# Expert down product in a mixture-of-experts kernel: one fp32 product replaced by three fp32r products of split operands

**Trace summary.** The page is one execution under the profiler, slowest core; times in us unless marked ns, Lnnn a source line. Parts: engine busy times, 40 slices in busy tenths (PEclk is TensorE's granted clock), DMA queues, the critical chain, the costliest instruction groups (busy, mean ns, idle before and its releaser), DMA issues. The chain is left out here.

```text
span 1697.2 us, 29281 instructions
## 1 busy us (share of the span) xinstructions
PE 1501.9 (88%) x11102; PEld 1147.1 (68%) x11102; DVE 688.0 (41%) x1408; ACT 566.0 (33%) x1225; POOL 71.6 (4%) x94
## 2 busy tenths in 40 slices
PE   2799999999957988888898879989949999999967
PEld 2799999888746777777677667868824445445522
DVE  3423333111066567566666726445532111112125
ACT  6211111111135665665575543214411111111114
POOL 0000000000001100100100100000110000000012
PEclk9899999999967797998988988999959999999988
DMA  3311111332113254155136305524459999999956
GB/s 127 68 38 49 49 43 50 99 98 82 67 33 83 47 128 105 24 127 127 49 81 161 67 19 172 208 68 174 174 222 416 372 357 370 370 361 369 361 217 259
DMA packets 230998, 267.04 MB, mean 157 GB/s; under 512 B 147552, under 2 KB 193376, under 8 KB 217584
## 3 DMA queue, kind: packets, MB, share of 16 engines
q1 hardware_dynamic: 226288, 248.73, 44.4%
q0 software_dynamic: 4608, 16.78, 2.5%
HBM read 185.79 MB, written 79.69 MB: 156 GB/s over the span
## 5 line engine op out<-in xcount | busy, mean ns | idle before, releaser
L343 PE MATMUL proj_ps<-xh,wh 128*128 128x348 f32 (+1 forms) x736 | 256.1, 348 | 8.2 <-DVE wl L399 8.2
L343 PE MATMUL proj_ps<-xh,wl 128*128 128x348 f32 (+1 forms) x736 | 256.2, 348 | 0.0
L343 PE MATMUL proj_ps<-xl,wh 128*128 128x348 f32 (+1 forms) x736 | 256.0, 348 | 0.0
L1762 PE MATMUL hh_ps<-w_gu,xT 128*128 128x512 f32 x512 | 228.0, 599 | 3.2 <-DMA w_gu<-in_e_up 3.2
L1762 PEld LDWEIGHTS hh_ps<-w_gu,xT 128*128 128x128 f32 x512 | 96.3, 193 | 112.3 <-issue 108.6
L399 DVE TENSOR_TENSOR wl<-w_in_sb,wh 128x1024 fp32r<-128x1024 f32 x36 | 44.0, 1226 | 292.7 <-ACT wh L361 292.7
L343 PEld LDWEIGHTS proj_ps<-xh,wh 128*128 128x128 f32 x736 | 139.0, 189 | 19.8 <-DVE wl L399 8.6
L343 PEld LDWEIGHTS proj_ps<-xh,wl 128*128 128x128 f32 x736 | 139.1, 189 | 11.2
L343 PEld LDWEIGHTS proj_ps<-xl,wh 128*128 128x128 f32 x736 | 139.2, 189 | 10.8
L1779 PE MATMUL y_ps<-w_dn,hT 128*128 128x512 f32 x256 | 115.2, 593 | 1.2 <-DVE y L1903 1.2
L1893 DVE SCALAR_TENSOR_TENSOR sg_e<-sg_e,hh_ps 128x256 f32<-128x256 f32 x32 | 13.5, 421 | 193.7 <-ACT sg_e L1824 193.7
(11 more groups left out here) (323 smaller groups left out, 2541.1 us busy)
## 6 DMA issues: line engine op xcount, KB each, us to landing
w_gu<-in_e_gate SPq DMA_DIRECT2D x32, 1024.0 KB, 6.9
w_gu<-in_e_up SPq DMA_DIRECT2D x32, 1024.0 KB, 9.4
w_dn<-in_e_down SPq DMA_DIRECT2D x32, 1024.0 KB, 12.3
x_slots<-cT SPq DMA_DIRECT2D x48, 512.0 KB, 7.0
w_in_sb<-in_w_in SPq DMA_DIRECT2D x36, 512.0 KB, 3.9
xr<-x_slots SPq DMA_DIRECT2D x32, 512.0 KB, 13.4
y_rows<-y SPq DMA_DIRECT2D x32, 512.0 KB, 12.9
bias<-in_c_bias SPq DMA_DIRECT2D x8, 1088.0 KB, 5.8
```

Of the source, the lines that this page charges most:

```text
L343: last = pe.matmul(ps[:, u, g, 0:width], a[:, u, k], b[:, k, at:at + width], start=(k == 0 and a is wh and b is xh), stop=(k == KD - 1 and ...
L1762: last = pe.matmul(ps_h[:, u % 2].rearrange("p a f -> p (a f)"), xT[:, u % 2, k], w[:, u, :, k], start=(k == 0), stop=(k == KD - 1))
```

**Old kernel.**

- time, median of 3 runs: 1700.78 us (1697.24 to 1707.15)
- profiled execution: 1699.0 us, span 1697.2 us
- granted TensorE clock, mean: 0.927
- PE busy: 1501.9 us (88%)
- PEld busy: 1147.1 us (68%)
- DVE busy: 688.0 us (41%)
- ACT busy: 566.0 us (33%)
- experts' stage, first to last gate/up product: about 1270 to 1635 us of the span

**Task.**

```python
def expert_block(args):
    xblk, e = args                                        # xblk: 128 slots x 1024
    hmid = jax.nn.silu(xblk @ e_gate[e]) * (xblk @ e_up[e])   # 128 x 256
    return hmid @ e_down[e]                               # 128 x 1024

yb = lax.map(expert_block, (xb, block_expert)).reshape(cap, D)
y = jnp.zeros((N + 1, D), jnp.float32).at[slot_tok].add(yb.astype(jnp.float32) * slot_wt[:, None])
```

**Patch.** The fp32 down product (hidden values turned, 256 deep, by down weights) becomes three fp32r products that add up in the same PSUM bank: high hidden by high weights, high hidden by low weights, low hidden by high weights. ScalarE writes the turned hidden values rounded to fp32r and, behind that, the rounded down weights of the block in two copies of 128x1024. VectorE writes the two remainders, of the hidden values (128x256) and of the weights (128x2048), after it has copied out the output of the block before. TensorE's order stays; the down product waits for the remainders instead of the weights' DMA, and the hidden transposes wait in addition for the hidden remainder of the block before. Semaphores of the first stage are used again, from the values that they hold.

```diff
@@ -132,6 +132,7 @@
         "n_xa", "loaded", "squared", "scaled", "turned", "taken", "split", "own")
     GROUPS = 2
     PER = NB // GROUPS
+    t["norm_sems"] = (squared, 1 + (NB + 1) + GROUPS), (scaled, 1 + NB + 1), (turned, 2 + NB + 1)
     with ExitStack() as ctx:
         sb = lambda n, s, dt=F32: ctx.enter_context(nc.sbuf_tensor(n, s, dt))
         xall = t["cT"][:, 0:NB, 0:D]
@@ -1606,6 +1607,7 @@
     xg, yst = sems(*(f"e_xg{u}" for u in range(DEPTH_W))), sems("e_yst0", "e_yst1")
     tp, xt, mm, th, hm, ht, hc, dm, ye, own = sems(*(f"e_{k}" for k in "tp xt mm th hm ht hc dm ye own".split()))
     tld, tb, zs, spl, ix = sems("e_tld", "e_tb", "e_zs", "e_spl", "e_ix")
+    (wd_high, WD_HIGH), (wd_low, WD_LOW), (hid_low, HID_LOW) = t["norm_sems"]
     FK = F // P
     R2 = NB * TOPK
     tick = t["tick"]
@@ -1625,7 +1627,8 @@
         xr = [sb(f"xr{u}", [P, D]) for u in range(DEPTH_W)]
         xT = sb("xT", [P, 2, KD, P])
         sg, hmid = sb("sg_e", [P, 2, F]), sb("hmid", [P, 2, F])
-        hT = sb("hT", [P, 2, FK, P])
+        hT, hTl = sb("hT", [P, 2, FK, P], F32R), sb("hT_low", [P, 2, FK, P], F32R)
+        wdh, wdl = sb("wd_high", [P, 2, FK, D], F32R), sb("wd_low", [P, 2, FK, D], F32R)
         y = sb("y", [P, 2, D])
         ps_x = ctx.enter_context(nc.psum_tensor("x_ps", [P, KD, P], F32))
         ps_h = ctx.enter_context(nc.psum_tensor("hh_ps", [P, 2, 2, F], F32))
@@ -1765,27 +1768,30 @@
             def turn_hidden(n, u):
                 pe.wait_ge(hm, n + 3)
                 pe.wait_ge(hc, n + 1)
+                pe.wait_ge(hid_low, HID_LOW + n)
                 for k in range(FK):
                     last = pe.transpose(ps_t[:, k * P:(k + 1) * P], hmid[:, u % 2, k:F:FK], ident[:, :])
                 last.then_inc(ht, 1)
 
-            def down(n, u, i):
-                pe.wait_ge(wdn[u], i)
-                pe.wait_ge(hc, n + 2)
+            def down(n, u):
+                pe.wait_ge(wd_low, WD_LOW + n + 1)
+                pe.wait_ge(hid_low, HID_LOW + n + 1)
                 pe.wait_ge(ye, 2 * n + 1)
                 for hf in range(2):
                     c = slice(hf * 512, hf * 512 + 512)
                     for k in range(FK):
-                        last = pe.matmul(ps_y[:, c], hT[:, u % 2, k], wd[:, u, k, c], start=(k == 0), stop=(k == FK - 1))
+                        pe.matmul(ps_y[:, c], hT[:, u % 2, k], wdh[:, u % 2, k, c], start=(k == 0), stop=False)
+                        pe.matmul(ps_y[:, c], hT[:, u % 2, k], wdl[:, u % 2, k, c], start=False, stop=False)
+                        last = pe.matmul(ps_y[:, c], hTl[:, u % 2, k], wdh[:, u % 2, k, c], start=False, stop=(k == FK - 1))
                 last.then_inc(dm, 1)
 
 
             def step(n, u, rounds):
 
                 up(n, u, 32 * rounds[0])
-                if rounds[2] is not None:
-                    turn(n + 1, (u + 1) % DEPTH_W, 16 * rounds[2])
-                down(n - 1, (u - 1) % DEPTH_W, 16 * rounds[1])
+                if rounds[1] is not None:
+                    turn(n + 1, (u + 1) % DEPTH_W, 16 * rounds[1])
+                down(n - 1, (u - 1) % DEPTH_W)
                 turn_hidden(n, u)
 
             def run(lo, hi):
@@ -1797,10 +1803,10 @@
                 with pe.Fori(lo // DEPTH_W, last_turn) as i:
                     for u in range(1, DEPTH_W + 1):
                         n = i * DEPTH_W + u
-                        step(n, u % DEPTH_W, [i + 1 + (u + k) // DEPTH_W for k in (0, -1, 1)])
+                        step(n, u % DEPTH_W, [i + 1 + (u + k) // DEPTH_W for k in (0, 1)])
                 for n in range(last_turn * DEPTH_W + 1, hi):
-                    step(n, n % DEPTH_W, [turns(n), turns(n - 1), turns(n + 1) if n + 1 < hi else None])
-                down(hi - 1, (hi - 1) % DEPTH_W, 16 * turns(hi - 1))
+                    step(n, n % DEPTH_W, [turns(n), turns(n + 1) if n + 1 < hi else None])
+                down(hi - 1, (hi - 1) % DEPTH_W)
 
             both(pe, run)
 
@@ -1828,14 +1834,17 @@
 
                 act.wait_ge(dm, n + 1)
                 act.activation(hT[:, u % 2].rearrange("p k j -> p (k j)"), ps_t[:, 0:F], ACT.Copy).then_inc(hc, 1)
+                act.wait_ge(wdn[u], 16 * i)
+                for k in range(FK):
+                    act.activation(wdh[:, u % 2, k], wd[:, u, k], ACT.Copy).then_inc(wd_high, 1)
 
             def run(lo, hi):
                 take_x(lo, 0)
                 with act.Fori(lo // DEPTH_W, hi // DEPTH_W - 1) as i:
                     for u in range(DEPTH_W):
-                        body(i * DEPTH_W + u, u, i)
+                        body(i * DEPTH_W + u, u, i + 1)
                 for n in range(hi - DEPTH_W, hi):
-                    body(n, n % DEPTH_W, None, n + 1 < hi)
+                    body(n, n % DEPTH_W, turns(n), n + 1 < hi)
 
             both(act, run)
 
@@ -1902,17 +1911,27 @@
                     c = slice(hf * 512, hf * 512 + 512)
                     v.tensor_copy(y[:, u % 2, c], ps_y[:, c]).then_inc(ye, 1)
 
+            def remainders(n, u):
+                v.wait_ge(hc, n + 2)
+                v.tensor_tensor(hTl[:, u % 2].rearrange("p k j -> p (k j)"), ps_t[:, 0:F],
+                                hT[:, u % 2].rearrange("p k j -> p (k j)").bitcast(F32), ALU.subtract).then_inc(hid_low, 1)
+                v.wait_ge(wd_high, WD_HIGH + FK * (n + 1))
+                v.tensor_tensor(wdl[:, u % 2], wd[:, u], wdh[:, u % 2].bitcast(F32), ALU.subtract).then_inc(wd_low, 1)
+
             def run(lo, hi):
                 hidden(lo, 0)
+                remainders(lo, 0)
                 last_turn = hi // DEPTH_W - 1
                 with v.Fori(lo // DEPTH_W, last_turn) as i:
                     for u in range(1, DEPTH_W + 1):
                         n = i * DEPTH_W + u
                         hidden(n, u % DEPTH_W)
                         take_y(n - 1, (u - 1) % DEPTH_W, i * 2 + (u - 1) // 2 + 1)
+                        remainders(n, u % DEPTH_W)
                 for n in range(last_turn * DEPTH_W + 1, hi):
                     hidden(n, n % DEPTH_W)
                     take_y(n - 1, (n - 1) % DEPTH_W, (n - 1) // 2 + 1)
+                    remainders(n, n % DEPTH_W)
                 take_y(hi - 1, (hi - 1) % DEPTH_W, (hi - 1) // 2 + 1)
 
             places()
```

**Forecast.** The prediction took TensorE, without a gap, to bound the experts' stage, with DMA the doubt. 1700.8 - 20.5 us (shorter products) + 3.9 (last block) = 1684; with 2 us for DMA, 1686 us, range 1680 to 1702.

**After the run.** Change in run time: -1.2%.

The changed kernel takes 1682.37 us (median of four runs, 1680.20 to 1684.94); the kernel before, over its four runs up to then, 1699.03 us (1697.24 to 1707.15). The ratio is 0.9882, 95% interval 0.984 to 0.9923: faster by 1.2%.

The account below looks back on a forecast made before the run.

Parts of the forecast that it names:

- The pass rates: Down product, experts' stage: twelve fp32r passes at 0.231 us replace 3.43 us, 0.66 us less per block, 20.5 us over 31.
- The splitting is free in the middle: Experts' blocks but the last: parts ready about 5.5 us after the hidden transposes, under other TensorE work, not waited for.
- uncovered splitting: Last expert block: nothing covers the rounding copies and remainders, adding 4.5 us.
- the shorter product: Last expert block: its down product takes 0.66 us less, leaving +3.9 us there.
- a charge and a wide range for memory traffic: Experts' stage: 390 GB/s should nearly fit, perhaps with a little waiting; 2 us added, range up to 1702 us.
- The only doubt that was named: Experts' stage DMA: 4.19 MB per block of 10.76 us needs 390 GB/s, with engines already occupied throughout at 369.
- The rival to the other side: Experts' stage: 369 GB/s is the limit, block near 11.4 us, about 1710 us; slower by over 0.5% given 0.07.

**Why the prediction was right on the mechanism and charged too much for the memory.**

**Main cause.** The kernel got faster because TensorE, which sets the pace of the experts' stage without a gap, needs less time for the down product: twelve passes of 512 columns in fp32r (the rounded format of the split operands), 0.23 us each, take the place of four fp32 products that show as eight records of 0.43 us. The time from one expert block to the next went from 11.42 to 10.75 us, which over 30 blocks gave 20.0 us back; the last block, where nothing covers the splitting, cost 4.25 us. With the product alone put back to fp32, and all the splitting and every new wait kept, the block was 11.42 us again. With one of the three products left out it was 9.85 us.

**The pass rates, taken from other stages.** The forecast took 0.231 us a pass from a projection in an earlier stage, 3.43 us for the old product from the timeline, and so a gain of 0.66 us a block. Measured: 0.67. With one of the three products left out, four passes fewer, the block moved by 10.75 - 9.85 = 0.90 us, 0.225 us a pass. The Trainium skill, FP8 and Floating Point Precision, TensorE Precision Notes, says that a true fp32 product makes four passes through the array; the trace agrees in kind: an fp32 product of 512 columns takes two records of 0.43 us, 3.7 times one fp32r product of 0.231 us. Three products for one are therefore a gain, not a loss.

**The splitting is free in the middle.** The forecast said that the parts would be ready before the next block's gate and up product and the transposes behind it ended. So it was: the weights' remainder ended at 1468.56 us, 2.9 us before the product that reads it (1471.44). ScalarE's two copies took 1.99 us (2.06 assumed), VectorE's remainder of 128x2048 2.29 us (2.45 assumed, twice the 1.226 us of half its size; one instruction in place of two took 0.16 us less). The Trainium skill, VectorE: DVE Perf Modes, in its section on the TRN2 errata, gives (N + 151) / 0.96 ns for an fp32 add of two tensors with N elements in each partition, 2291 ns at N = 2048; the page of the profile shows 2293 for this subtraction.

**The last block: two terms missed, and luck in their sum.** The forecast added 4.5 us for uncovered splitting and subtracted 0.66 for the shorter product: +3.9. Measured up to the last output copy: +4.25, but made of other terms. The wait between the copy of the hidden values and the product grew by 3.45 us only (from 0.83 to 4.28): TensorE had already waited there before the change, for VectorE's copy of an output, and the forecast did not subtract that wait; the splitting itself took 4.28 us. The product did not shrink: it grew from 3.71 to 4.51 us. TensorE had been idle for 4.69 us, and the window from 1618 to 1621 us has granted clock 0.50, 1.2 GHz of 2.4. The forecast had thought of no fall of the clock. That the sum of the two is off by only 0.4 us is luck: 1.05 us too much in one, 1.46 us too little in the other. With the last block alone done in fp32 and without splitting, TensorE idled 1.24 us, the granted clock stayed 1.00, the product took 3.67 us, and the stretch from the last tanh to the last output copy was 7.92 us instead of 12.17.

**The parts before the middle.** The forecast had no term for them, and they happened to cancel: the experts began 2.67 us earlier, in code that the change does not touch, and the second block took 2.05 us longer, again at a lowered clock. So a part of the closeness of 1684 to 1682.4 is luck; the 20.0 us of the middle are not.

**The step that failed: a charge and a wide range for memory traffic.** The terms added up to 1684 us, the time was 1682.4; to the sum 2 us were added for the DMA. The only doubt that was named, for the range up to 1702 us and for the 0.23 chance of no change, was that DMA engines busy for 1.00 of the time at 369 GB/s might have little room left. The charge measured nothing; it is the largest single miss among the terms. The kernel after ran at 390 GB/s with no wait of TensorE for it; with most of the load of the blocks' rows left out, 12% less traffic at the same work, the block stayed at 10.75 us. With one product left out the traffic rose to 422 GB/s and the block was still TensorE's 9.85 us, the same as with most of the rows' load left out too (372 GB/s), though the loads now fell slowly behind and lived on the weights loaded ahead. With two products left out the traffic bound the block, at 423 GB/s and 9.92 us. In stretches of 20 us all these runs show a DMA share of about 1.0, from 0.94 to 1.02, so the share did not tell a stretch with room from one without. What could have been read from the trace before is the rate: the loads alone had reached 420 GB/s, 8% above the 390 that the change needed. The sum without the charge would have been the better forecast. The totals cannot show a difference of 2 us (four runs of the kernel before lie between 1697 and 1707 us); the blocks of 10.75 us with and without the traffic do.

The limit found, 423 GB/s, is close to the 425 GB/s that the Trainium skill, DMA: Bandwidth & Descriptors, section Bandwidth, states for 16 MB loads on one core alone. The same section gives about 358 GB/s for each core when both cores of a pair stream. One core ran here, and the kernel after moved 372 to 404 GB/s in every stretch of 20 us from 1300 to 1580 us; no run here shows two cores.

**The rival to the other side** had the traffic at its limit already at 369 GB/s, the block kept at 11.4 us and a time of about 1710 us. The block of 10.75 us at 390 GB/s refutes it.

**What to carry to other kernels.**

Where TensorE has no gap and multiplies in fp32, price a product by its passes: here three fp32r products of split operands (0.69 us for 512 columns) beat one fp32 product (0.86 us), as the other engines had room to split both operands behind the product in progress. Look then for the block that has no successor: there the splitting lies bare, and the idle time that it makes can lower TensorE's clock for the product behind it (4.69 us of idle here, then 0.50). Judge whether memory has room by the GB/s of the stage against the highest stretch of the same trace, not by the busy share of the DMA engines.

**What was not expected of the hardware.**

- The DMA share stood between 0.94 and 1.04 in every stretch of 20 us from 1300 to 1580 us, in all eight traces, from 334 to 424 GB/s. It did not show how close the limit was. The time from issue to landing did: 7.2 us for a gate load at 390 GB/s, 11.1 us and rising at 422, and 18.0 us at 423, where the block was bound.
- One idle stretch of TensorE can cost twice. After 4.69 us of waiting the granted clock was 0.50; with the last product in fp32 behind the same wait, it took 6.65 us instead of 3.67. In the second block of the stage a longer idle time went with a much longer block in six of the eight traces: with the idle time before the hidden transposes at 3.1 us the block took 11.47 us in the kernel before, and 11.49 in the kernel with one product left out; with 3.5 to 3.7 us it took 13.52 to 13.76, in the kernel after with granted clock 0.66 from 1280 to 1285 us. As one of the two short ones has the splitting and its waits, these alone do not cause it; why the idle time differs is open.
- Stages that no edit touched differ by more than the effects at the end: the first tanh of the experts' stage came between 1274.51 and 1283.76 us in the eight traces. In one of the late ones (1281.82) the granted clock from 500 to 1000 us was 0.83, in the earliest 0.88. Differences of some 4 us have to be read from stretches of the trace here, not from totals.
